# The clamp of a state space model's decays on ScalarE (Relu) or on VectorE

## The chip, the cores and the metric

One core of one Trainium2 chip runs the whole program. The metric is the device time of one execution in microseconds (us). Five engines work side by side, each on its own list of instructions and in that list's order: TensorE (PE in the profile, its weight loads PEld), VectorE (DVE), ScalarE (ACT), GpSimd (POOL) and SyncE (SP, which here only starts DMAs). They meet through semaphores: an instruction may wait until another engine has counted one up, and everything behind it on its own engine waits with it.

## The reference, cut to what matters

The program is two hybrid layers and then two attention layers on 256 tokens of width 1024, all in float32. A hybrid layer has a feed-forward part, a mixer and a second feed-forward part. The mixer holds a gated delta rule and a Mamba-2 state space model with 32 heads in 4 groups, computed in 2 chunks of 128 tokens. The lines that bear on the change:

```python
a_cum = jnp.cumsum(log_a, axis=2)
seg = a_cum[:, :, :, None] - a_cum[:, :, None, :]
decay = jnp.where(causal, jnp.exp(jnp.where(causal, seg, 0.0)), 0.0)
cb = jnp.einsum("bclgn,bcsgn->bclsg", Cc, Bc)
y_diag = jnp.einsum("bclsg,bclsgh,bcsghp->bclghp", cb, decay, xdt)
```

`seg` is at most 0 where the mask `causal` holds. The kernel computes exp(min(seg, 0)) everywhere and masks `cb` instead, which gives the same product. That min is the clamp.

## The kernel before, in words

All weight products are done in three passes (L703 to L705): each block of weights, 128 x 1024 numbers, is split into a rounded part (`w_hi`, a cast on ScalarE, L535) and a remainder (`w_lo`, a subtraction on VectorE or GpSimd, L544), and TensorE multiplies high by high, high by low and low by high. ScalarE and VectorE are two blocks ahead of TensorE (AHEAD = 2), in a ring of four buffers.

The state space model runs in the stage mix_c of each hybrid layer: `ssm_groups` walks over the 4 groups, and for each group over two sides of 4 heads; so there are 16 sides in the program. Each function (`pe_ssm`, `act_ssm`, `dve_ssm`, `pool_ssm`) is a generator cut in steps by `yield`; step after step, side 0 and then side 1 emit their instructions, then the tail of the group before (its norm). Between the steps every engine emits its share of 16 weight blocks of the stage: on TensorE two quarters of a block, 12 matmuls, per step.

For one side the work is, in the order of data:

- ScalarE takes exp of the cumulated sums (`ea`, L1696, 128x512), which TensorE's state matmul and GpSimd's `cs` (L1764) need.
- VectorE clamps: 8 instructions of 128x128 (L1719), one for each of 4 heads and 2 chunks, compute min(row - column, 0) into `ssm_w`.
- ScalarE takes exp of the 128x1024 result (`dec`, L1698).
- VectorE, behind the clamps, computes `xd` (L1726, twice), `bt` (L1731), `cb` (L1732) and `xe` (L1736) from what TensorE turned; then, once both sides have these, `w` = decay times `cb` (L1741, 128x1024).
- TensorE's state matmul (L1630) waits for `xe` and `ea`; ScalarE copies its result (L1706). Then 12 matmuls of weights, then the output `y` of the side (L1640, L1645), which waits for `w`, `cs` and the state's copy.
- VectorE adds the skip (L1750) and gates (L1756). The tail squares on ScalarE (L1777), sums on TensorE (L1817), takes the root on ScalarE (L1782, L1785), scales on VectorE (L1799), casts (L1789) and subtracts (L1804).

On ScalarE both sides' `ea` and `dec` stand ahead of both state copies. The square of a group and the cast of a block stand ahead of the next group's first `ea`.

Of the kernel before, what the change touches and what calls it, by code (L numbers as in the profile page):

```python
# [9 lines left out]
ALU = mybir.AluOpType  # L10
FN = mybir.ActivationFunctionType
AX_X = mybir.AxisListType.X

P = 128
S = 256
# [8 lines left out]
SI, SG, SH, SP, SN = 2048, 4, 32, 64, 128  # L24
# [123 lines left out]
def wide(mask, n, width=P):  # L148
    return mask.unsqueeze(1).to_broadcast([P, n, width])


def tile(i):
    return slice(i * P, i * P + P)
# [38 lines left out]
class Kernel:  # L192
    def __init__(self, nc, ctx, io):
# [32 lines left out]
        self.delta = [tuple(line(f"delta{side}_{e}", steps) for e, steps in (  # L226
            ("pe", DELTA_PE), ("act", DELTA_ACT), ("dve", DELTA_DVE), ("pool", DELTA_POOL))) for side in range(2)]
        self.ssm = [tuple(line(f"ssm{side}_{e}", steps) for e, steps in (
            ("pe", ("cb", "turned", "state", "y")), ("act", ("ea", "dec", "state")),
            ("dve", ("clamped", "xd", "bt", "cb", "xe", "w", "skip", "z")), ("pool", ("cs",)))) for side in range(2)]  # L230
        self.tail_act, self.tail_pe = line("tail_act", ("sq", "ln", "rs", "hi")), line("tail_pe", ("sum",))
        self.tail_dve = line("tail_dve", ("scaled", "lo"))
        self.merge_dve = line("merge_dve", ("s0", "s1", "s2", "s3", "d0", "both0", "lo0", "d1", "both1", "lo1", "d2",
# [939 lines left out]
def scol(k, what, t, h, n=1):  # L1173
    at = (2 * ("dt", "ac", "te").index(what) + t) * SH + h
    return k.cols[:, at:at + n]
# [426 lines left out]
HN = HG // 2  # L1602


def per_head(a):
    return a.rearrange("p (h s) -> p h s", h=HN)
# [74 lines left out]
def act_rows_in(k, l, g):  # L1681

    first = l * SH + g * HG
    k.nc.scalar.wait_ge(k.rows_out, 16 * (l + 1))
    k.nc.scalar.dma_start(k.spread[g % 2][:, :].rearrange("p (h s) -> p h s", h=HG),
                          k.io["rows"][first:first + HG, :].unsqueeze(0).to_broadcast([P, HG, S])).then_inc(
                              k.rows_in[g % 2], 16)


def act_ssm(k, r, g, side):  # L1690
    nc, (pe, act, dve, pool), b = k.nc, k.ssm[side], Heads(k, g, side)
    yield
    nc.scalar.wait_ge(b.ac_in, 16 * (r // 2 + 1))
    if r:
        nc.scalar.wait_ge(pe.sem, pe.on(r - 1, "y"))
    nc.scalar.activation(per_head(b.cs), per_head(b.ac)[:, :, P:S], FN.Exp).then_inc(act.sem, act.one(r, "ea"))  # L1696
    nc.scalar.wait_ge(dve.sem, dve.on(r, "clamped"))
    nc.scalar.activation(b.w, b.w, FN.Exp).then_inc(act.sem, act.one(r, "dec"))  # L1698
    if side == 1 and g + 2 < SG:
        for pe, act, dve, pool in k.ssm:  # L1700
            nc.scalar.wait_ge(act.sem, act.on(r, "ea"))
            nc.scalar.wait_ge(dve.sem, dve.on(r, "clamped"))
        act_rows_in(k, r // SG, g + 2)
    yield
    nc.scalar.wait_ge(pe.sem, pe.on(r, "state"))
    nc.scalar.copy(b.state, b.bank(0)[:, 0:S]).then_inc(act.sem, act.one(r, "state"))  # L1706
    yield
    yield
    yield


def dve_ssm(k, r, g, side):
    nc, (pe, act, dve, pool), b = k.nc, k.ssm[side], Heads(k, g, side)
    yield
    nc.vector.wait_ge(b.ac_in, 16 * (r // 2 + 1))
    for h in range(HN):
        for t in range(2):
            o = slice(h * S + t * P, h * S + t * P + P)
            ins = nc.vector.tensor_scalar(b.w[:, o], b.ac[:, o], scol(k, "ac", t, b.h0 + h), 0.0, ALU.subtract,  # L1719
                                          ALU.min)  # L1720
    ins.then_inc(dve.sem, dve.one(r, "clamped"))
    nc.vector.wait_ge(pe.sem, pe.on(r, "turned"))
    over = lambda a: a.unsqueeze(2).to_broadcast([P, HN, SP])
    for t in range(2):
        c = slice(t * S, t * S + S)
        ins = nc.vector.tensor_tensor(per_head(b.xd[:, c]), per_head(b.xt_p[:, c]), over(scol(k, "dt", t, b.h0, HN)),  # L1726
                                      ALU.mult)
        if t == 0:
            continue
        ins.then_inc(dve.sem, dve.one(r, "xd"))  # L1730
    nc.vector.tensor_copy(b.bt, b.cb_p[:, tile(2)]).then_inc(dve.sem, dve.one(r, "bt"))  # L1731
    nc.vector.tensor_tensor(b.cb.rearrange("p (t l) -> p t l", t=2),  # L1732
                            b.cb_p[:, 0:2 * P].rearrange("p (t l) -> p t l", t=2), wide(con1(k, "causal"), 2),
                            ALU.mult).then_inc(dve.sem, dve.one(r, "cb"))
    nc.vector.wait_ge(dve.sem, dve.on(r, "xd"))
    nc.vector.tensor_tensor(per_head(b.xe), per_head(b.xd[:, 0:S]), over(scol(k, "te", 0, b.h0, HN)),  # L1736
                            ALU.mult).then_inc(dve.sem, dve.one(r, "xe"))
    yield
    nc.vector.wait_ge(act.sem, act.on(r, "dec"))
    nc.vector.wait_ge(dve.sem, dve.on(r, "cb"))  # L1740
    nc.vector.tensor_tensor(per_head(b.w), per_head(b.w), b.cb.unsqueeze(1).to_broadcast([P, HN, S]),  # L1741
                            ALU.mult).then_inc(dve.sem, dve.one(r, "w"))
    yield
    yield
    yield
    nc.vector.wait_ge(pe.sem, pe.on(r, "y"))
    if r:
        nc.vector.wait_ge(k.tail_dve.sem, k.tail_dve.on(r - 1, "scaled"))
    for c in range(2):
        ins = nc.vector.scalar_tensor_tensor(b.y[:, c, :], k.xbc[:, b.c0 + c, :], par1(k, "ssm_d", b.c0 + c),  # L1750
                                             b.y_p[:, c * S:c * S + S], ALU.mult, ALU.add)
    ins.then_inc(dve.sem, dve.one(r, "skip"))
    nc.vector.wait_ge(dve.sem, dve.on(r, "skip"))
    if g == 0:
        nc.vector.wait_ge(k.unit_act.sem, k.unit_act.on(r // SG * NPLAIN + (SI + DH * DK) // 256 - 1, "out"))
    nc.vector.tensor_tensor(b.y, b.y, k.z[:, b.c0:b.c0 + 2, :], ALU.mult).then_inc(dve.sem, dve.one(r, "z"))  # L1756
# [132 lines left out]
def act_mixer1(k, w, l):  # L1889
    w.behind.append(act_pre_rs(k, 3 * l + 1))  # L1890
    act_stream(k, w, f"mix_a{l}")
    w.settle()
    k.nc.scalar.preload_act_table_set(LN_EXP)
    act_beside(k, w, f"mix_z{l}", act_delta_all(k, l), 1, beside_delta)
    for g in range(2):
        act_rows_in(k, l, g)
    act_stream(k, w, f"mix_b{l}", act_late(k, w, f"mix_z{l}", k.z, FN.Silu, 2))
    w.settle()
    k.nc.scalar.preload_act_table_set(LN_EXP)
    act_beside(k, w, f"mix_c{l}", ssm_groups(act_ssm, act_tail, k, l), 2, beside_heads)  # L1900
    act_stream(k, w, f"branch_s{l}", act_late(k, w, f"mix_c{l}", k.gates, FN.Sigmoid, 1))
    for part in ("branch_d", "mix_out"):
        act_stream(k, w, f"{part}{l}")


def dve_mixer1(k, w, l, n):
    w.behind.append(dve_pre_rs(k, n))
    dve_stream(k, w, f"mix_a{l}")
    w.settle()
    k.nc.vector.wait_ge(k.rows_out, 16 * (l + 1))  # L1910
    dve_beside(k, w, f"mix_z{l}", dve_delta_all(k, l), 1, beside_delta)
    dve_stream(k, w, f"mix_b{l}")
# [970 lines left out]
```

## Time and profile before

| what | value |
|---|---|
| time, median of 3 runs | 2620.87 us (2616.07 to 2622.11) |
| profiled execution: its own time | 2623.18 us |
| its span in the profile | 2621.6 us |
| TensorE busy | 2405.8 us, 92% of the span |
| VectorE busy | 1642.1 us, 63% |
| ScalarE busy | 1279.2 us, 49% |
| GpSimd busy | 335.0 us, 13% |
| mean granted TensorE clock | 0.947 of full speed |

The span is the time between the first and the last instruction; the execution's own time has a little more around it. A busy share is a mean over stages with different limits: here nearly all stages keep TensorE full, and the stages in which it waits are short.

### The profile page before, as it was taken

What the parts mean: (1) busy time and instruction counts of PE and PEld (TensorE: products, weight loads), DVE (VectorE), ACT (ScalarE), POOL (GpSimd) and SP (SyncE); (2) the same over time, 40 slices, a digit from 0 to 9 for tenths busy, and PEclk for the clock granted to TensorE, in tenths of its full rate; (3) what the DMA queues carried; (4) which work ended last, traced back from release to release, by engine and by line L of the source; (5) the groups of instructions that cost most, each with busy time, mean ns of one, the idle gap of its engine ahead of it and who ended that gap; (6) DMA issues with size and microseconds to landing.
All of it is one profiled execution on the core that took longest, in us unless ns stands there. A gap on an engine that the chain in (4) does not pass through costs nothing.

```text
span 2621.6 us, 50185 instructions
## 1 busy us (share of the span) xinstructions
PE 2405.8 (92%) x21244; PEld 2325.7 (89%) x21244; DVE 1642.1 (63%) x2542; ACT 1279.2 (49%) x1876; POOL 335.0 (13%) x182
## 2 busy tenths in 40 slices
PE   8998989977999999999799869999889899878998
PEld 8998878976999999989689769999877899867997
DVE  6655655676676566556556775766555775565774
ACT  5446533543554454465336435544434664435653
POOL 0003312410000000033114200000000340001420
PEclk9999989988999999999899979999997999978998
DMA  6655611641556565557116525666541566422663
GB/s 212 184 181 160 181 34 66 189 149 57 185 181 188 180 192 185 185 146 204 39 32 203 153 68 170 190 191 199 157 123 49 153 195 185 131 73 72 196 187 109
DMA packets 393884, 388.93 MB, mean 148 GB/s; under 512 B 25447, under 2 KB 390973, under 8 KB 392381
## 3 DMA queue, kind: packets, MB, share of 16 engines
q1 hardware_dynamic: 390128, 371.45, 46.7%
q10 hardware_dynamic: 3532, 14.28, 1.6%
q8 instruction: 168, 2.75, 0.4%
q14 instruction: 56, 0.45, 0.0%
HBM read 384.46 MB, written 1.17 MB: 147 GB/s over the span
## 4 chain that ended last, share of the span: by engine, by line
PE 74%; DVE 15%; ACT 7%; issue 3%; DMA 1%; POOL 0%; ACTq 0%; SPq 0%; DVEq 0%
PE psum L703 21%; PE psum L704 21%; PE psum L705 21%; DVE w_lo L544 3%; ACT w_hi L535 3%; PE psum L1305 3%; DVE psum L950 2%; DVE ssm_w L1719 1%; ACT psum L929 1%; PE psum L1640 1%; PE psum L2463 1%; PE psum L1817 1%; DVE pad L938 1%; PE psum L1370 1%; PE psum L1365 1%
## 5 line engine op out<-in xcount | busy, mean ns | idle before, releaser
L703 PE MATMUL psum<-x_hi,w_hi 128*128 128x256 f32 (+1 forms) x3936 | 1130.1, 287 | 50.7 <-DVE x_lo L779 27.3
L544 DVE TENSOR_TENSOR w_lo<-raw,w_hi 128x1024 fp32r<-128x1024 f32 (+2 forms) x610 | 729.4, 1204 | 633.6 <-ACT w_hi L535 631.6
L704 PE MATMUL psum<-x_lo,w_hi 128*128 128x256 f32 (+1 forms) x3936 | 1113.1, 283 | 0.0
L705 PE MATMUL psum<-x_hi,w_lo 128*128 128x256 f32 (+1 forms) x3936 | 1112.6, 283 | 0.0
L535 ACT CAST w_hi<-raw 128x1024 fp32r<-128x1024 f32 x720 | 722.5, 1024 | 328.6 <-PE psum L705 308.1
L703 PEld LDWEIGHTS psum<-x_hi,w_hi 128*128 128x128 f32 (+1 forms) x3936 | 757.9, 193 | 63.5 <-issue 37.9
L704 PEld LDWEIGHTS psum<-x_lo,w_hi 128*128 128x128 f32 (+1 forms) x3936 | 755.2, 192 | 2.8 <-issue 1.0
L705 PEld LDWEIGHTS psum<-x_hi,w_lo 128*128 128x128 f32 (+1 forms) x3936 | 755.7, 192 | 0.4
L544 POOL TENSOR_TENSOR w_lo<-raw,w_hi 128x1024 fp32r<-128x1024 f32 x110 | 272.2, 2475 | 1812.1 <-ACT w_hi L535 1812.1
L703 PE MATMUL psum<-hid_hi,w_hi 128*128 128x256 f32 x1056 | 295.8, 280 | 0.7 <-DVE hid_lo L2636 0.7
L704 PE MATMUL psum<-hid_lo,w_hi 128*128 128x256 f32 x1056 | 295.7, 280 | 0.0
L705 PE MATMUL psum<-hid_hi,w_lo 128*128 128x256 f32 x1056 | 295.7, 280 | 0.0
L704 PEld LDWEIGHTS psum<-hid_lo,w_hi 128*128 128x128 f32 x1056 | 200.1, 190 | 0.0
L703 PEld LDWEIGHTS psum<-hid_hi,w_hi 128*128 128x128 f32 x1056 | 199.1, 189 | 1.1 <-issue 1.1
L705 PEld LDWEIGHTS psum<-hid_hi,w_lo 128*128 128x128 f32 x1056 | 199.0, 188 | 0.0
L950 DVE SCALAR_TENSOR_TENSOR psum<-pad,pv,psum 128x256 f32<-128x256 f32 x288 | 117.1, 481 | 6.4 <-ACT psum L929 6.4
L885 ACT CAST hid_hi<-up 128x512 fp32r<-128x512 f32 x44 | 27.3, 621 | 139.4 <-DVE up L908 139.4
L876 ACT ACTIVATE gate<-gate 128x512 f32<-128x512 f32 x44 | 27.8, 632 | 109.5 <-DVE gate L895 109.5
L977 ACT ACTIVATE qkv<-psum 128x512 f32<-128x512 f32 x48 | 28.7, 598 | 101.6 <-DVE psum L950 101.5
L950 DVE SCALAR_TENSOR_TENSOR psum<-pads,pv,psum 128x256 f32<-128x256 f32 x176 | 72.7, 482 | 0.0
L703 PE MATMUL psum<-ys_hi,w_hi 128*128 128x256 f32 x256 | 71.0, 277 | 0.0
L704 PE MATMUL psum<-ys_lo,w_hi 128*128 128x256 f32 x256 | 70.8, 277 | 0.0
(320 smaller groups left out, 2959.4 us busy)
## 6 DMA issues: line engine op xcount, KB each, us to landing
raw<-in_w_in SPq DMA_DIRECT2D x448, 256.0 KB, 3.1
raw<-in_ffn_w_in SPq DMA_DIRECT2D x352, 256.0 KB, 3.4
raw<-in_ffn_w_out SPq DMA_DIRECT2D x176, 256.0 KB, 3.2
raw<-in_w_up SPq DMA_DIRECT2D x176, 256.0 KB, 3.3
raw<-in_w_down SPq DMA_DIRECT2D x88, 256.0 KB, 3.1
raw<-in_ssm_w_branch SPq DMA_DIRECT2D x64, 256.0 KB, 3.2
ssm_spread<-row_scratch ACTq DMA_DIRECT2D x8, 1024.0 KB, 5.0
raw<-in_dn_w_branch SPq DMA_DIRECT2D x32, 256.0 KB, 3.1
```

Source lines behind the costliest of these rows:

```text
L535: nc.scalar.copy(k.hi[b % RING][:, 0:n], k.raw[b % RING][:, 0:n]).then_inc(k.hi_made, 1)
L544: eng.tensor_tensor(k.lo[b % RING][:, 0:n], k.raw[b % RING][:, 0:n], k.hi[b % RING][:, 0:n].bitcast(F32), ALU.subtract).then_inc(k.lo_made ...
L703: nc.tensor.matmul(out, wh, xh, start=start, stop=False, skip_group_check=True)
L704: nc.tensor.matmul(out, wh, xl, start=False, stop=False, skip_group_check=True)
L705: return nc.tensor.matmul(out, wl, xh, start=False, stop=stop, skip_group_check=True)
L876: nc.scalar.activation(g, g, FN.Silu).then_inc(a.sem, a.one(n, "gate"))
L885: nc.scalar.copy(flat(k.hid_h[:, two(i), :]), k.ub[:, n % 2, :]).then_inc(a.sem, a.one(n, "hi"))
L929: nc.scalar.activation(acc[:, j, :], pad[:, j, taps - 1:taps - 1 + S], FN.Identity, scale=weight(j, taps - 1), bias=bias(j) if bias else 0 ...
L938: nc.vector.tensor_tensor(pad[:, :, taps - 1:taps - 1 + S], pair(k.bank(u.bank)), k.rs(), ALU.mult).then_inc(d.sem, d.one(n, "pad"))
L950: nc.vector.scalar_tensor_tensor(acc[:, j, :], pad[:, j, t:t + S], weight(j, t), acc[:, j, :], ALU.mult, ALU.add).then_inc(d.sem, d.one(n, ...
L977: nc.scalar.activation(flat(dst[:, c:c + 2, :]), acc, FN.Silu).then_inc(k.silu_act.sem, k.silu_act.one(n, "out"))
L1305: ins = nc.tensor.matmul(out[half(a), square(i)], lhs(i, a), rhs(i, a), start=True, stop=True, skip_group_check=True)
```

## The change

The 8 clamps of a side leave VectorE. ScalarE computes max(column - row, 0) as a Relu with scale -1 and the column as bias, 8 instructions of 128x128, waits for the last of them, and takes exp with scale -1. The semaphore step "clamped" of VectorE becomes "gaps" of ScalarE. Before the first group of a layer ScalarE waits for the columns ("cols"), which VectorE had in its own order; VectorE no longer waits for the rows' DMA. The DMA that refills the rows' buffer waits for "gaps" of both sides.

```diff
+    if g == 0:
+        nc.scalar.wait_ge(k.small_dve.sem, k.small_dve.on(r // SG, "cols"))
...
     nc.scalar.activation(per_head(b.cs), per_head(b.ac)[:, :, P:S], FN.Exp).then_inc(act.sem, act.one(r, "ea"))
-    nc.scalar.wait_ge(dve.sem, dve.on(r, "clamped"))
-    nc.scalar.activation(b.w, b.w, FN.Exp).then_inc(act.sem, act.one(r, "dec"))
+    for h in range(HN):
+        for t in range(2):
+            o = slice(h * S + t * P, h * S + t * P + P)
+            ins = nc.scalar.activation(b.w[:, o], b.ac[:, o], FN.Relu, scale=-1.0, bias=scol(k, "ac", t, b.h0 + h))
+    ins.then_inc(act.sem, act.one(r, "gaps"))
+    nc.scalar.wait_ge(act.sem, act.on(r, "gaps"))
+    nc.scalar.activation(b.w, b.w, FN.Exp, scale=-1.0).then_inc(act.sem, act.one(r, "dec"))
     if side == 1 and g + 2 < SG:
         for pe, act, dve, pool in k.ssm:
-            nc.scalar.wait_ge(act.sem, act.on(r, "ea"))
-            nc.scalar.wait_ge(dve.sem, dve.on(r, "clamped"))
+            nc.scalar.wait_ge(act.sem, act.on(r, "gaps"))
         act_rows_in(k, r // SG, g + 2)
...
 def dve_ssm(k, r, g, side):
     nc, (pe, act, dve, pool), b = k.nc, k.ssm[side], Heads(k, g, side)
     yield
-    nc.vector.wait_ge(b.ac_in, 16 * (r // 2 + 1))
-    for h in range(HN):
-        for t in range(2):
-            o = slice(h * S + t * P, h * S + t * P + P)
-            ins = nc.vector.tensor_scalar(b.w[:, o], b.ac[:, o], scol(k, "ac", t, b.h0 + h), 0.0, ALU.subtract,
-                                          ALU.min)
-    ins.then_inc(dve.sem, dve.one(r, "clamped"))
     nc.vector.wait_ge(pe.sem, pe.on(r, "turned"))
```

ScalarE in the third group of the first layer, before, from the square of the group ahead to the state copies (`ssm_spread` holds the rows, `gate` is the buffer of the state):

```order
L1777 ACTIVATE tmp<-tmp 128x1024 [waits tail_dve,ssm1_dve,ssm0_dve]
L535 CAST w_hi_66<-raw_62 128x1024 [waits mm_done,raw0_landed]
L1696 ACTIVATE ssm_cs<-ssm_spread_103 128x512 [waits ssm0_pe,ssm_rows0_in]
L1698 ACTIVATE ssm_w<-ssm_w 128x1024 [waits ssm0_dve]
L1696 ACTIVATE ssm_cs<-ssm_spread_103 128x512 [waits ssm1_pe,ssm_rows0_in]
L1698 ACTIVATE ssm_w<-ssm_w 128x1024 [waits ssm1_dve]
L1706 COPY gate<-psum 128x256 [waits ssm0_pe]
L1706 COPY gate<-psum 128x256 [waits ssm1_pe]
```

and the same place now (lines behind the change have moved: L1696 is L1698, L1698 is L1705):

```order
L1776 ACTIVATE tmp<-tmp 128x1024 [waits tail_dve,ssm1_dve,ssm0_dve]
L535 CAST w_hi_66<-raw_62 128x1024 [waits mm_done,raw0_landed]
L1698 ACTIVATE ssm_cs<-ssm_spread_103 128x512 [waits ssm0_pe,ssm_rows0_in]
L1702 ACTIVATE ssm_w<-ssm_spread_103,cols 128x128 x8
L1705 ACTIVATE ssm_w<-ssm_w 128x1024 [waits ssm0_act]
L1698 ACTIVATE ssm_cs<-ssm_spread_103 128x512 [waits ssm1_pe,ssm_rows0_in]
L1702 ACTIVATE ssm_w<-ssm_spread_103,cols 128x128 x8
L1705 ACTIVATE ssm_w<-ssm_w 128x1024 [waits ssm1_act]
L1712 COPY gate<-psum 128x256 [waits ssm0_pe]
L1712 COPY gate<-psum 128x256 [waits ssm1_pe]
```

Eight instructions per side stand between `ea` and `dec`, side 1's `ea` stands behind side 0's Relus, and `dec` waits for ScalarE itself. VectorE at the same place, before, from the last subtraction of a weight block to the first `w`:

```order
L544 TENSOR_TENSOR w_lo_70<-raw_62,w_hi_66 128x1024 [waits hi_made]
L1719 TENSOR_SCALAR ssm_w<-ssm_spread_103,cols 128x128 [waits ssm_rows0_in]
L1719 TENSOR_SCALAR ssm_w<-ssm_spread_103,cols 128x128 x7
L1726 TENSOR_TENSOR ssm_xd<-psum,cols 128x256 [waits ssm0_pe]
L1726 TENSOR_TENSOR ssm_xd<-psum,cols 128x256
L1731 COPY ssm_bt<-psum 128x128
L1732 TENSOR_TENSOR ssm_cb<-psum,con_74 128x256
L1736 TENSOR_TENSOR ssm_xe<-ssm_xd,cols 128x256 [waits ssm0_dve]
L1719 TENSOR_SCALAR ssm_w<-ssm_spread_103,cols 128x128 [waits ssm_rows0_in]
L1719 TENSOR_SCALAR ssm_w<-ssm_spread_103,cols 128x128 x7
L1726 TENSOR_TENSOR ssm_xd<-psum,cols 128x256 [waits ssm1_pe]
```

and now, from the same subtraction to both `w` (L1726 is L1725 now, L1741 is L1740):

```order
L544 TENSOR_TENSOR w_lo_70<-raw_62,w_hi_66 128x1024 [waits hi_made]
L1725 TENSOR_TENSOR ssm_xd<-psum,cols 128x256 [waits ssm0_pe]
L1725 TENSOR_TENSOR ssm_xd<-psum,cols 128x256
L1730 COPY ssm_bt<-psum 128x128
L1731 TENSOR_TENSOR ssm_cb<-psum,con_74 128x256
L1735 TENSOR_TENSOR ssm_xe<-ssm_xd,cols 128x256 [waits ssm0_dve]
L1725 TENSOR_TENSOR ssm_xd<-psum,cols 128x256 [waits ssm1_pe]
...
L1740 TENSOR_TENSOR ssm_w<-ssm_w,ssm_cb 128x1024 [waits ssm0_dve,ssm0_act]
L1740 TENSOR_TENSOR ssm_w<-ssm_w,ssm_cb 128x1024 [waits ssm1_dve,ssm1_act]
```

The clamps are gone from VectorE's list; nothing else on VectorE, TensorE, GpSimd or SyncE has changed its place. ScalarE's list holds 42 loads of activation tables before and 42 now.

## Rows read from the trace of the kernel before

**Rows 1.** TensorE's waits, whole span: us in total, times, longest.

```profile
PE psum L1630 <- DVE ssm_xe L1736: 52.5, 16, 5.3
```

**Rows 2.** Chain that ended last, 540 to 680 us, shares by line.

```profile
by line: DVE ssm_w L1719 13.9%; issue 8.2%; PE psum L703 6.4%; PE psum L704 6.3%; PE psum L705 6.1%; DVE w_lo L544 6.1%; PE psum L1640 6.1%; PE psum L1817 5.6%; DVE tmp L1750 4.6%; DVE ssm_xd L1726 3.8%; ACT w_hi L535 3.7%; DVE tmp L1799 3.
```

**Rows 3.** Busy us of PE, PEld, DVE, ACT, POOL; PEclk, DMA share, GB/s.

```profile
594.00:622.00 28.00, 18.62 (x150) 16.59 (x150) 21.01 (x44) 9.62 (x13) 3.12 (x2) 0.82 0.20 57
680.00:760.00 80.00, 80.00 (x692) 79.95 (x690) 51.09 (x59) 38.66 (x49) 0.00 (x0) 1.00 0.61 190
```

**Rows 4.** Timeline of VectorE, third group: start us, us, instruction, [idle before].

```profile
606.26 2.65 DVE L1719 TENSOR_SCALAR ssm_w<-ssm_spread,cols 128x128 f32<-128x128 f32 x8
608.83 0.74 DVE L1726 TENSOR_TENSOR ssm_xd<-psum,cols 128x256 f32<-128x256 f32 x2
...
610.03 0.41 DVE L1736 TENSOR_TENSOR ssm_xe<-ssm_xd,cols 128x256 f32<-128x256 f32 x1
...
614.46 2.35 DVE L1741 TENSOR_TENSOR ssm_w<-ssm_w,ssm_cb 128x1024 f32<-128x1024 f32 x2
```

**Rows 5.** Timeline of ScalarE, third group.

```profile
604.99 0.63 ACT L1696 ACTIVATE ssm_cs<-ssm_spread 128x512 f32<-128x512 f32 x1
608.95 1.06 ACT L1698 ACTIVATE ssm_w<-ssm_w 128x1024 f32<-128x1024 f32 x1 [3.33 <-DVE ssm_w L1719]
609.91 0.61 ACT L1696 ACTIVATE ssm_cs<-ssm_spread 128x512 f32<-128x512 f32 x1
613.05 1.06 ACT L1698 ACTIVATE ssm_w<-ssm_w 128x1024 f32<-128x1024 f32 x1 [2.53 <-DVE ssm_w L1719]
614.01 0.35 ACT L1706 COPY gate<-psum 128x256 f32<-128x256 f32 x1
```

**Rows 6.** Timeline of TensorE, second, third and fourth group.

```profile
592.42 1.99 PE L1817 MATMUL psum<-tmp,ones 128*128 128x256 f32 x8
...
614.60 1.22 PE L1630 MATMUL psum<-ssm_xe,ssm_bt 128*128 128x256 f32 x2 [2.88 <-DVE ssm_xe L1736]
...
618.00 0.66 PE L1640 MATMUL psum<-ssm_w,ssm_xd 128*64 128x128 f32 x8
...
620.77 1.99 PE L1817 MATMUL psum<-tmp,ones 128*128 128x256 f32 x8
...
642.37 1.22 PE L1630 MATMUL psum<-ssm_xe,ssm_bt 128*128 128x256 f32 x2 [2.88 <-DVE ssm_xe L1736]
...
646.08 1.12 PE L1640 MATMUL psum<-ssm_w,ssm_xd 128*64 128x128 f32 x8
...
649.91 1.99 PE L1817 MATMUL psum<-tmp,ones 128*128 128x256 f32 x8
```

**Rows 7.** Timeline of ScalarE: first `ea` of the first, second and fourth group.

```profile
554.72 0.63 ACT L1696 ACTIVATE ssm_cs<-ssm_spread 128x512 f32<-128x512 f32 x1
...
575.76 0.62 ACT L1696 ACTIVATE ssm_cs<-ssm_spread 128x512 f32<-128x512 f32 x1
...
632.75 0.62 ACT L1696 ACTIVATE ssm_cs<-ssm_spread 128x512 f32<-128x512 f32 x1
```

**Rows 8.** Timeline of ScalarE elsewhere: two activations with a column as bias.

```profile
226.13 0.69 ACT L1089 ACTIVATE heads_ssm<-heads_ssm 32x128 f32<-32x128 f32 x2 [3.65 <-DVE heads_ssm L1131]
```

**Rows 9.** Groups by line: ScalarE, engine op out<-in xcount | busy us, mean ns.

```profile
L929 ACT ACTIVATE psum<-pad,pv 128x256 f32<-128x256 f32 x96 | 46.4, 514 | 31.1 <-DVE pad L938 28.1
...
L822 ACT ACT_TABLE_LOAD x10 | 12.8, 1283 | 0.2
...
L1089 ACT ACTIVATE heads_ssm<-heads_ssm 32x128 f32<-32x128 f32 x4 | 1.4, 394 | 7.1 <-DVE heads_ssm L1131 7.1
```

**Rows 10.** Timeline of VectorE, end of the first group.

```profile
567.33 2.36 DVE L544 TENSOR_TENSOR w_lo<-raw,w_hi 128x1024 fp32r<-128x1024 f32 x2 [0.39 <-ACT w_hi L535]
569.61 0.69 DVE L1051 TENSOR_TENSOR gates<-psum,rs 128x512 f32<-128x512 f32 x1
570.65 0.87 DVE L1750 SCALAR_TENSOR_TENSOR tmp<-qkv,pv,psum 128x256 f32<-128x256 f32 x2 [0.36 <-PE psum L1645]
```

More of the change, by code:

```diff
@@ L228, in __init__ @@
         self.ssm = [tuple(line(f"ssm{side}_{e}", steps) for e, steps in (
-            ("pe", ("cb", "turned", "state", "y")), ("act", ("ea", "dec", "state")),
-            ("dve", ("clamped", "xd", "bt", "cb", "xe", "w", "skip", "z")), ("pool", ("cs",)))) for side in range(2)]
+            ("pe", ("cb", "turned", "state", "y")), ("act", ("ea", "gaps", "dec", "state")),
+            ("dve", ("xd", "bt", "cb", "xe", "w", "skip", "z")), ("pool", ("cs",)))) for side in range(2)]
         self.tail_act, self.tail_pe = line("tail_act", ("sq", "ln", "rs", "hi")), line("tail_pe", ("sum",))
```

## The prediction, made before the changed kernel ran

> **What bounds the kernel now.** I read the waits of TensorE first, since TensorE is busy for 92% of the span. The longest entry of the whole span is the state matmul waiting for `xe` of VectorE, 52.5 us in 16 waits, one per side of the state space model [rows 1]. The chain that ended last, in the first layer's mix_c, then tells what VectorE did in that time: the clamps (L1719) are the largest part of it, 13.9% of 140 us, so 19.5 us in one layer [rows 2]. The windows show the limits: in the third group TensorE is busy for 18.6 of 28 us at a granted clock of 0.82, while after mix_c it is busy for 80 of 80 us at 1.00 [rows 3]. So time won in mix_c is not won back by anything behind it: behind it TensorE's own work sets the pace.
>
> The timelines show the order within a group. ScalarE starts `ea` at 604.99, then sits until VectorE's clamps are done, twice (3.33 and 2.53 us) [rows 5]. VectorE needs 2.57 us for 8 clamps (606.26 to 608.83), 1.61 us from `xd` to the end of `xe`, and the same 4.1 us again for side 1, and both `w` come last, 614.46 to 616.81 [rows 4]. TensorE runs side 1's state matmul at 614.60 and reaches the output `y` at 618.00 [rows 6]. From `ea` to `y` this takes 13.01 us, and VectorE is the engine that is late in nearly all of it.
>
> **The change, part by part.** Removed: 128 clamps, 16 x 2.57 = 41 us of VectorE, all of it in front of an `xe` for which TensorE waits. Added: 128 Relus on ScalarE, in front of the exp. The trace has no Relu. The nearest row has the same form, 128 columns, scale -1 and a column as bias: 394 ns for one [rows 9], 0.69 us for two in a row [rows 8], so the second comes 0.296 us after the first. I take this: 8 Relus need 7 x 0.296 + 0.394 = 2.47 us. The upper bound from the same row is no overlap at all, 0.394 each; beyond it lies the 128x256 activation with two columns, 0.514 [rows 9]. Below, I take nothing off: TensorE's own chain is then as late (next paragraph).
>
> The path of one group, from the start of its first `ea` (time 0), on ScalarE: in these rows an instruction begins about 0.10 us before the end of the one ahead (exp at 608.95 for 1.06, next at 609.91). `ea` 0 to 0.63; Relus 0.53 to 3.00; exp 3.04 to 4.10, since it waits for the last Relu; side 1's `ea` 4.00 to 4.63; Relus 4.53 to 7.00; exp 7.04 to 8.10; state copies from 8.00, the first ends at 8.35 (0.35 for one) [rows 5]. `y` of side 0 can begin at 8.4. The state copy stays behind side 1's exp, so that this order on ScalarE, and no longer VectorE, sets `y`. Queued behind the new Relus are those copies, the next weight cast, and later the square and the root of the tail; the cast would be ready for TensorE a group ahead, and the root waits for TensorE's sums anyway.
>
> What is late next is close to it. VectorE: `xd` starts where the clamps started, 1.27 us after `ea`; `xe` is done at 1.27 + 1.61 = 2.9, side 1's 1.53 later (1.61 less 0.08 of overlap), at 4.4; TensorE's state matmul of side 1 waits for its `ea` until 4.68; from there to `y` it takes 3.40 us (614.60 to 618.00) or, with a lower clock, 3.71 (642.37 to 646.08) [rows 6]: 8.1 to 8.4. `w` of side 1 is done at 8.10 + 1.2 = 9.3, before its half of `y` begins at about 9.8. I put `y` at 8.5, in the fourth group at 8.6, where VectorE has a `gates` (0.6 us) ahead of `xd` [rows 10]. The length of `y` I leave as it is, by group: 2.77 us in the third (618.00 to 620.77), 3.83 in the fourth (646.08 to 649.91), where the clock is lower, and their mean, 3.3, in the second [rows 6].
>
> The sum, from `ea` to the end of `y` (the start of L1817) [rows 6, 7]:
> - Second group: 592.42 - 575.76 = 16.66 before, 8.5 + 3.3 = 11.8 now: 4.8 won.
> - Third: 620.77 - 604.99 = 15.78 before, 8.5 + 2.77 = 11.3 now: 4.5.
> - Fourth: 649.91 - 632.75 = 17.16 before, 8.6 + 3.83 = 12.4 now: 4.7.
> - First: here no tail stands between, and VectorE becomes the bound. `w` of side 1 ends at 9.4, then 0.39 us of waiting for the cast as before, two subtractions 2.28, a `gates` 0.6 (0.69 less the overlap): the skip of side 0 starts at 12.7. From there to the next `ea` the trace has 575.76 - 570.65 = 5.11 us [rows 7, 10], so 17.8 against 575.76 - 554.72 = 21.04 before: 3.2 won.
>
> From the end of `y` to the next group's `ea` nothing changes: TensorE sums, ScalarE takes the root, VectorE scales, each long free by then. So a layer wins 17.2 us and both win 34.4. The profiled execution took 2623.18 us in all, its span 2621.6; less 34.4 that is 2588.8. The median of the runs is 2.3 us lower, so I predict 2587 us.
>
> At nothing I cost four edits. The wait for "cols" at a layer's first group: the columns were written before the delta rule, and VectorE's list had passed them. The wait of `dec` for ScalarE's own Relus costs 0.04 us, which is in the path. The rows' DMA is issued behind "gaps" of both sides, at 7 of the path, and its buffer is needed two groups later, over 30 us away; if that cover went, a group would wait for its landing. GpSimd's `cs` starts at the end of `ea` as before and for side 1 would be ready at about 6.
>
> By the rows of this case the two engines are about equal at this size: 0.32 us a clamp on VectorE (2.57 by 8), 0.296 from one like activation to the next on ScalarE [rows 4, 8]. The Trainium skill, page "ScalarE: Activation LUTs", section "Rules for kernel authors", speaks against the change: relu, max and min belong on VectorE, which is faster per element. By that rule the change would lose, with the time of the first rival; by the rows it does not depend on which engine is quicker at one clamp, since VectorE was late and ScalarE idle.
>
> **The rivals.**
> 1. *ScalarE is the slower place for it: slower than before.* ScalarE then works in series what two engines shared: `ea`, Relus, exp, for both sides, ahead of the copies. Each 0.1 us more per Relu adds 16 x 0.1 = 1.6 us to a group's path, 12.8 in all. The gain of 34.4 is gone at 0.27 us more, so at 0.565 us from one Relu to the next. At 0.63, the length of the 128x512 `ea` [rows 5], the time would be 2620.9 + 8 = 2629. For it: two engines become one in series. Against it: 0.394 [rows 9] and even 0.514 for a larger form lie under that point. A table switch before Relus and exp would do the same: 32 loads of 1.283 us [rows 9] are 41 us, hence 2620.9 - 34.4 + 41 = 2628; but the list holds 42 loads before and after, so none is added. The Trainium skill ("ScalarE: Activation LUTs", section "Table sets: the hidden batching unit") says that relu is in every set, which agrees.
> 2. *Relus do not overlap: a smaller gain.* At 0.394 us each a group's path is 1.57 us longer, 12.5 us in all: 2599. With one more wait of 0.9 us per group (a cast or a subtraction that has become late, as TensorE reaches its blocks earlier): 2606. For it: a pair is all that the rows show of overlap. Against it: casts and exps overlap in these timelines as well.
> 3. *The clamps were hidden: no change, 2621.* If `y` waited for something else that ends at 13 anyway, taking VectorE's work away would move nothing. For it: `cs`, the copies and TensorE's own 12 matmuls lie in the same stretch. Against it: ScalarE's 3.33 and 2.53 us and TensorE's 52.5 are waits for this very work [rows 1, 5].
>
> **How the numbers follow.** The forecast gets 0.74, rival 2 gets 0.16, rival 1 gets 0.05, rival 3 gets 0.05. The likeliest case by itself spans 2580 (every `y` at the short 2.77 us and nothing in its way) to 2599 (no overlap). The range 2579 to 2606 takes in rival 2 and leaves out the other two, a tenth, and some of the ends. A measurement of this kernel can tell about 0.2%, 5 us, from no change. So faster 0.90, same 0.05, slower 0.05.
>
> **What would show it right or wrong.** In the changed profile: the wait of the state matmul for `xe` falls from 52.5 us to under 20; 8 Relus take about 2.5 us; from a group's first `ea` to its `y` it is about 8.5 us instead of 13; `y` begins right after the first state copy; the second to fourth groups take 4.5 us less, the first 3.2; behind mix_c nothing changes its length. It is wrong if Relus take over 0.4 us each, if `y` begins well after the state copy, or if the time from `y` to the next `ea` grows.

## The result, and the profile after

| | before | changed |
|---|---|---|
| time, median of 4 runs each | 2618.47 us (2611.50 to 2622.11) | 2575.40 us (2574.57 to 2577.96) |
| profiled execution, its span | 2621.6 us | 2576.4 us |
| mean granted TensorE clock | 0.947 | 0.957 |
| mix_c of the first layer | 111.06 us | 91.91 us |
| mix_c of the second layer | 111.2 us | 91.6 us |

The ratio is 0.9845, with a 95% interval of 0.983 to 0.986: faster by 1.5%, 43 us. The forecast was 2587 us, 34.4 us less than before; the time lies 3.6 us under the low end of the range. Here and below mix_c runs from the start of a layer's first turning matmul (L1618) to the start of the sums of its last tail (L1816 now). Of the 45.2 us between the two spans, 38.7 lie in the two mix_c stages.

The waits of TensorE in the changed kernel (us in total, times, longest) answer [rows 1]:

```profile
PE psum L1630 <- DVE ssm_xe L1735: 19.3, 14, 3.3
...
PE psum L1640 <- ACT gate L1712: 4.0, 3, 1.5
...
PE psum L1630 <- ACT ssm_cs L1698: 2.2, 2, 1.1
```

The wait for `xe` has gone from 52.5 to 19.3 us, and what has come in its place is small: 4.0 us in all, in 3 of the 8 groups, for the state copy that the forecast put last.

The windows of the changed kernel have the columns of [rows 3]: start and end, length, busy time (and instructions) of TensorE, its weight loads, VectorE, ScalarE and GpSimd, granted clock, DMA share, GB/s. They are mix_c of the first layer, its third group, the `y` of that group, and the stretch behind mix_c.

```profile
556.24:648.15 91.91, 75.45 (x629) 68.65 (x629) 65.33 (x107) 58.19 (x117) 13.81 (x8) 0.93 0.34 104
590.50:614.30 23.80, 18.61 (x152) 16.78 (x151) 15.96 (x28) 14.20 (x29) 3.83 (x2) 0.93 0.23 69
610.00:612.77 2.77, 2.77 (x48) 2.60 (x48) 2.52 (x3) 1.08 (x2) 0.00 (x0) 1.00 0.00 0
648.15:746.60 98.45, 98.27 (x840) 97.81 (x841) 65.28 (x75) 53.18 (x66) 0.00 (x0) 1.00 0.61 188
```

The same stage before, and the `y` of its fourth group:

```profile
550.62:661.68 111.06, 80.09 (x628) 72.58 (x628) 81.26 (x171) 39.86 (x53) 12.90 (x8) 0.83 0.28 86
...
646.08:649.91 3.83, 3.83 (x50) 3.66 (x49) 0.12 (x1) 0.00 (x0) 0.00 (x0) 0.71 0.41 137
```

Read the stage in two parts. TensorE is idle for 111.06 - 80.09 = 30.97 us before and 91.91 - 75.45 = 16.46 us after: 14.5 us less waiting. And it is busy for 4.6 us less with the same matmuls (628 and 629 in the records), at a granted clock of 0.93 instead of 0.83. In the second layer the two parts are 12.1 and 7.4 us; over both, TensorE waits for 26.6 us less and is busy for 12.1 us less. The third group shows it in small: the same 18.6 us of busy TensorE, in 23.80 us instead of 28.00 [rows 3]. Behind mix_c TensorE is full as before, and nothing is paid back there.

ScalarE in the third group of the changed kernel answers [rows 5]; the whole path of the forecast stands in it:

```profile
601.61 0.62 ACT L1698 ACTIVATE ssm_cs<-ssm_spread 128x512 f32<-128x512 f32 x1
602.14 2.43 ACT L1702 ACTIVATE ssm_w<-ssm_spread,cols 128x128 f32<-128x128 f32 x8
604.60 1.06 ACT L1705 ACTIVATE ssm_w<-ssm_w 128x1024 f32<-128x1024 f32 x1
605.56 0.61 ACT L1698 ACTIVATE ssm_cs<-ssm_spread 128x512 f32<-128x512 f32 x1
606.08 2.43 ACT L1702 ACTIVATE ssm_w<-ssm_spread,cols 128x128 f32<-128x128 f32 x8
608.54 1.06 ACT L1705 ACTIVATE ssm_w<-ssm_w 128x1024 f32<-128x1024 f32 x1
609.51 0.62 ACT L1712 COPY gate<-psum 128x256 f32<-128x256 f32 x2
```

No row has idle time ahead of it: ScalarE works through from `ea` to the copies, where it sat for 3.33 and 2.53 us before. The group of Relus, over the span, has this row (least, median, greatest ns):

```profile
L1702 ACT ACTIVATE ssm_w<-ssm_spread,cols x128: 384/387/394, 560.9 to 1536.1; 128x128 f32<-128x128 f32 x128
```

A Relu takes 387 ns and 8 take 2.43 us, so one follows the other by (2.43 - 0.387) / 7 = 0.292 us. The Trainium skill, page "ScalarE: Activation LUTs", section "What ACT_TABLE_LOAD costs", gives about 280 ns and 0.833 ns per element for an activation with a column as bias, and an overlap of about 93 ns; for 128 columns that is an estimate of 387 and 294 ns, and the trace agrees.

TensorE in the second, third and fourth group of the changed kernel answers [rows 6]:

```profile
586.26 0.66 PE L1640 MATMUL psum<-ssm_w,ssm_xd 128*64 128x128 f32 x8 [1.25 <-ACT gate L1712]
...
604.54 0.70 PE L1630 MATMUL psum<-ssm_xe,ssm_bt 128*128 128x256 f32 x2 [2.68 <-DVE ssm_xe L1735]
...
606.32 1.09 PE L1630 MATMUL psum<-ssm_xe,ssm_bt 128*128 128x256 f32 x2 [1.08 <-ACT ssm_cs L1698]
...
610.00 0.66 PE L1640 MATMUL psum<-ssm_w,ssm_xd 128*64 128x128 f32 x8
...
633.52 0.74 PE L1640 MATMUL psum<-ssm_w,ssm_xd 128*64 128x128 f32 x8
...
636.37 1.99 PE L1816 MATMUL psum<-tmp,ones 128*128 128x256 f32 x8
```

In the second group `y` waits 1.25 us for the state copy. In the third the copy ends at about 609.86 and TensorE's own 12 matmuls, which began behind the state matmul of 606.32, reach `y` at 610.00: the two paths tie. In the fourth the copy ends at 633.00 and `y` begins 0.52 us behind it: there TensorE's own chain is the later one. By group of the first layer, from the first `ea` (577.84, 601.61, 624.75; the first group's is 560.35) to the start of the sums (589.03, 612.77, 636.37):

| group | before | forecast | measured | of it `ea` to `y` | `y` |
|---|---|---|---|---|---|
| first, to the next `ea` | 21.04 | 17.8 | 17.49 | | |
| second | 16.66 | 11.8 | 11.19 | 8.42 | 2.77 |
| third | 15.78 | 11.3 | 11.16 | 8.39 | 2.77 |
| fourth | 17.16 | 12.4 | 11.62 | 8.77 | 2.85 |

From the end of `y` to the next `ea` it takes 12.58 and 11.98 us, against 12.57 and 11.98 before [rows 6, 7 for 592.42 and 620.77].

### The profile page after: what moved, and what is told of

Its sections match the earlier page's. It is cut to its first block and busy times, and to the rows that moved or that the text cites. A ratio compares the mean times of both kernels' runs of the same rounds, so it can differ in the third digit from the quotient of the medians.

```text
span 2576.4 us, 50183 instructions
## 1 busy us (share of the span) xinstructions
PE 2384.7 (93%) x21244; PEld 2304.9 (89%) x21244; DVE 1610.2 (62%) x2414; ACT 1315.8 (51%) x2004; POOL 336.5 (13%) x182
```

## The experiments

Theory: a group's time was VectorE's clamps in front of `xe`; with them gone, ScalarE's chain and TensorE's chain (state matmul, 12 matmuls, `y`) end close to each other, at 8.4 us behind `ea`, and a TensorE that idles less also gets a higher clock. Rivals: the gain comes from ScalarE's new order or from elsewhere and not from the clamps; or ScalarE alone is now the bound, so that more could be had from it. Times are medians; the ratio is to runs of the kernel before on the same chip, with a 95% interval; mix_c is for the first and the second layer.

| kernel | time, us | ratio to before | mix_c, us |
|---|---|---|---|
| before, again | 2613.51 (2603.56 to 2625.14) | 0.9984 (0.9967 to 1.0) | 109.2, 110.5 |
| changed, again | 2579.62 (2572.27 to 2581.81) | 0.9853 (0.9833 to 0.9872) | 91.7, 93.3 |
| clamps back on VectorE too | 2617.38 (2609.21 to 2623.74) | 0.9999 (0.9983 to 1.0015) | 110.8, 111.2 |
| no clamp | 2575.93 (2573.00 to 2580.87) | 0.9844 (0.9824 to 0.9865) | 91.4, 90.8 |
| Relus twice | 2624.26 (2612.79 to 2626.55) | 1.0020 (1.0005 to 1.0035) | 113.4, 116.0 |
| 6 matmuls ahead of `y` | 2581.33 (2577.78 to 2592.11) | 0.9880 (0.9859 to 0.9901) | 96.2, 95.8 |
| 6 ahead, clamps split | 2577.94 (2575.85 to 2583.45) | 0.9866 (0.9846 to 0.9885) | 90.7, 92.8 |
| 18 ahead of `y` | 2575.42 (2570.37 to 2581.90) | 0.9844 (0.9821 to 0.9868) | 92.5, 92.9 |
| clamps split | 2574.26 (2572.02 to 2577.06) | 0.9838 (0.9815 to 0.9861) | 91.5, 91.4 |
| 18 ahead, clamps split | 2574.75 (2571.36 to 2581.15) | 0.9843 (0.9821 to 0.9866) | 92.4, 92.6 |

**Both kernels again**, unedited.

> The changed kernel once more, for its time and for a second profile. Theory A (path): the gain lies inside mix_c, where a layer's stretch from the first turning matmul to the last sum of the tail went from 111.1 and 111.2 us to 91.9 and 91.6 us, 38.8 us in all; the rest of the 45.2 us between the two spans (6.4 us) is difference between executions. Then mix_c takes 91.7 +- 0.5 us twice again, the time is 2575 +- 4 us, and stretches that the change doesn't touch (the last 168.4 against 162.7 us, the delta rule 48.8 against 52.4) come out either way. Theory B (more than the path): VectorE and the clock help outside mix_c too; then those stretches repeat at 162.7 and 52.4.

> The kernel before, timed against itself, for a second profile. Theory A: ratio 1.000 within 0.2%, mix_c 111 us twice, and the untouched stretches differ from the first profile's by some us in either direction (the last one anywhere from 162 to 169 us). Theory B: the untouched stretches repeat (168.4 us, 48.8 us), so that their difference belongs to the change.

Beside the changed kernel stand 23 runs of the one before, with a median of 2617.57 us and a spread from 2606.22 to 2625.95. The gain is 38 us. The expectation for the changed kernel missed in two places: 2579.62 us is above 2575 +- 4, and mix_c of the second layer is 93.3 us and not 91.7 +- 0.5. The windows of mix_c in the two new profiles, the kernel before and then the changed one:

```profile
550.44:659.66 109.22, 78.37 (x629) 71.04 (x629) 81.17 (x171) 39.91 (x53) 12.89 (x8) 0.84 0.28 87
1472.34:1582.88 110.54, 78.95 (x628) 71.90 (x629) 81.17 (x171) 39.92 (x53) 12.90 (x8) 0.86 0.28 86
...
551.77:643.50 91.73, 74.05 (x628) 67.77 (x628) 64.26 (x107) 58.31 (x117) 14.90 (x8) 0.94 0.34 104
1457.62:1550.94 93.32, 75.19 (x628) 68.44 (x628) 64.25 (x107) 58.29 (x117) 14.90 (x8) 0.93 0.33 102
```

Between them mix_c differs by 219.8 - 185.1 = 34.7 us. TensorE waits for 26.6 us less, as in the first pair of profiles; it is busy for 8.1 us less, where the first pair has 12.1. So the path repeats, and the part that goes with the clock differs from execution to execution. The kernel before alone moves by 20 us over these 23 executions; the base of the forecast, 2620.87, was a median of three.

**The clamps back on VectorE**, beside the Relus, into a spare tile: VectorE's work is restored, and with it the wait of the rows' DMA for VectorE.

```diff
+            nc.scalar.wait_ge(dve.sem, dve.on(r, "xd"))
         act_rows_in(k, r // SG, g + 2)
...
     nc, (pe, act, dve, pool), b = k.nc, k.ssm[side], Heads(k, g, side)
     yield
+    nc.vector.wait_ge(b.ac_in, 16 * (r // 2 + 1))
+    if side:
+        nc.vector.wait_ge(k.ssm[0][2].sem, k.ssm[0][2].on(r, "xe"))
+    spare = flat(k.ub[:, :, :])
+    for h in range(HN):
+        for t in range(2):
+            o, i = slice(h * S + t * P, h * S + t * P + P), 2 * h + t
+            nc.vector.tensor_scalar(spare[:, i * P:i * P + P], b.ac[:, o], scol(k, "ac", t, b.h0 + h), 0.0,
+                                    ALU.subtract, ALU.min)
     nc.vector.wait_ge(pe.sem, pe.on(r, "turned"))
```

> ScalarE keeps the Relus, and VectorE computes the clamps as well, at their old place ahead of xd, into a buffer that nobody reads. Theory A: VectorE's path is back, side 1's xe is done at 1.3 + 2 x 4.1 = 9.6 us after ea, y begins at 13.0 to 13.4, mix_c takes 111 us again and the time is 2614 to 2622 us; TensorE waits for xe about 52 us again and its clock falls again. Rival (the exp on ScalarE waited for VectorE, and that wait alone was the loss): ScalarE doesn't wait any more, so the time stays near 2576 us.

The whole gain is gone, and TensorE's wait is back:

```profile
PE psum L1630 <- DVE ssm_xe L1745: 51.3, 16, 6.1
```

ScalarE here has the changed kernel's order, Relus and all; so the gain is VectorE's work in front of `xe`, some 40 us of clamps before, and nothing that ScalarE does otherwise.

What these 40 us consist of shows in three rows, a clamp and GpSimd's `cs` of the kernel before, and side 1's clamps of this kernel (all in the third group):

```profile
606.26 1.28 DVE L1719 TENSOR_SCALAR ssm_w<-ssm_spread,cols 128x128 f32<-128x128 f32 x1
...
605.69 1.77 POOL L1764 TENSOR_TENSOR ssm_cs<-ssm_cs,qkv 128x512 f32<-128x512 f32 x1 [22.94 <-ACT ssm_cs L1696]
...
610.00 1.66 DVE L1729 TENSOR_SCALAR up<-ssm_spread,cols 128x128 f32<-128x128 f32 x8
```

In the kernel before, one clamp of each side takes 0.69 to 1.31 us and the other seven 0.27 us each; the long one meets GpSimd's `cs` and ends 0.08 us behind it, on all 16 sides. The waiting in it is 13.8 us in all. Where no `cs` meets them, as on side 1 here, 8 clamps take 1.66 us, one 0.20 us after the other. This kernel is therefore not the old one in every part: since side 1's `ea` comes earlier, `cs` of side 1 meets side 0's `xe` (1.15 us instead of 0.41 in the third group) and no longer side 1's clamps, and side 1's `xe` ends 9.48 us behind `ea`, against 9.55 before. Whether part of the gain could be had with the clamps on VectorE and `cs` at another time was not tried.

**No clamp.** This kernel leaves the subtraction and the clamp out and takes exp of the bare rows. The rows' DMA waits for "dec" instead of "gaps".

```diff
-    for h in range(HN):
-        for t in range(2):
-            o = slice(h * S + t * P, h * S + t * P + P)
-            ins = nc.scalar.activation(b.w[:, o], b.ac[:, o], FN.Relu, scale=-1.0, bias=scol(k, "ac", t, b.h0 + h))
-    ins.then_inc(act.sem, act.one(r, "gaps"))
-    nc.scalar.wait_ge(act.sem, act.on(r, "gaps"))
-    nc.scalar.activation(b.w, b.w, FN.Exp, scale=-1.0).then_inc(act.sem, act.one(r, "dec"))
+    nc.scalar.activation(b.w, b.ac, FN.Exp).then_inc(act.sem, act.one(r, "dec"))
```

> No Relus and no clamps: exp reads the rows as they are (the subtraction of the column and the clamp are left out). Theory A: ScalarE's path ends at about 3.8 us instead of 8.4, but TensorE's own, from side 1's state matmul (4.5) over 12 matmuls to y, ends at 7.9 to 8.1, so y comes 0.4 us earlier per group: 3 us in all, 2572 us. Rival (the 128 Relus cost their 37 us on the path): 4.5 us less per group, 2540 us.

It is as fast as the changed kernel, within the intervals: leaving out 128 Relus gains nothing in sum, where 0.4 us per group were expected. By group it is gains against losses. In the first layer the first group is 2.5 us and the second 0.8 us shorter than in the changed kernel, the third 1.9 us and the fourth 0.9 us longer. ScalarE's chain is shorter by 2 x 2.4 us per group, so another chain sets the time there, and the timelines of VectorE and then GpSimd in the third group (first `ea` at 596.63) show that this chain got longer:

```profile
597.90 0.75 DVE L1719 TENSOR_TENSOR ssm_xd<-psum,cols 128x256 f32<-128x256 f32 x2
...
599.09 1.53 DVE L1729 TENSOR_TENSOR ssm_xe<-ssm_xd,cols 128x256 f32<-128x256 f32 x1
...
601.73 0.41 DVE L1729 TENSOR_TENSOR ssm_xe<-ssm_xd,cols 128x256 f32<-128x256 f32 x1
```

```profile
597.33 3.00 POOL L1757 TENSOR_TENSOR ssm_cs<-ssm_cs,qkv 128x512 f32<-128x512 f32 x2 [19.92 <-ACT ssm_cs L1698]
```

With both `ea` early, GpSimd computes `cs` of both sides in one stretch, 597.33 to 600.33, and side 0's `xe` beside it takes 1.53 us instead of 0.41. In the second and fourth group of that layer it takes 0.98 and 0.93. Each of these `xe` ends 0.28 to 0.29 us behind the end of `cs`: it is held until that is done. So side 0's state matmul comes 4.04 us behind `ea` (at 600.67) instead of 2.93, and `y` at 605.91, 9.28 behind it; that `y` then takes 3.77 us. In the changed kernel all 16 `xe` lie between 413 and 418 ns. The Trainium skill, page "GPSIMD Engine Reference", section "1. Specifications", says that GpSimd shares its SBUF interfaces with VectorE and contends with VectorE instructions of two SBUF inputs; `xe` is one, and the trace agrees.

**The Relus twice**, the first eight into a spare tile.

```diff
-    for h in range(HN):
-        for t in range(2):
-            o = slice(h * S + t * P, h * S + t * P + P)
-            ins = nc.scalar.activation(b.w[:, o], b.ac[:, o], FN.Relu, scale=-1.0, bias=scol(k, "ac", t, b.h0 + h))
+    spare = flat(k.ub[:, :, :])
+    for out in (spare, b.w):
+        for h in range(HN):
+            for t in range(2):
+                o, i = ...
+                ins = nc.scalar.activation(out[:, i], b.ac[:, o], FN.Relu, scale=-1.0,
+                                           bias=scol(k, "ac", t, b.h0 + h))
```

> Every Relu twice, the first time into a buffer that nobody reads: the price of a Relu per clamp goes from 0.291 to 0.58 us, just over the 0.565 at which the prediction put the end of the gain. Theory A: each side's path on ScalarE is 2.33 us longer, y begins at 13.0 us after ea instead of 8.4, 4.66 us per group, 37 us in all: 2612 us, near the kernel before. Rival (ScalarE has idle time to hide them, TensorE sets y): under 10 us more, below 2586 us.

All of the gain is lost: 16 Relus per side, twice the 0.292 us for each clamp, is where the first rival put its point (0.565 us). The time was expected at 2612 us and is 12 us more. TensorE's waits name the two places on ScalarE's chain now:

```profile
PE psum L1640 <- ACT gate L1715: 23.4, 8, 4.0
...
PE psum L1630 <- ACT ssm_cs L1698: 21.1, 8, 3.4
...
PE psum L1630 <- DVE ssm_xe L1738: 13.5, 6, 3.3
```

So ScalarE's chain has no slack left: the second 128 Relus cost (229.4 - 183.6) / 128 = 0.36 us each, above their 0.292. The trace has both parts of these 45.8 us. `y` begins 13.06 to 13.10 us behind `ea` in all 8 groups, 36.8 us later in sum than in the changed kernel; and in the second to fourth groups `y` itself is 9.1 us longer in sum, 4.39 to 5.32 us in five of the six. The `y` of the two fourth groups:

```profile
642.78:645.55 2.77, 2.77 (x49) 2.60 (x49) 2.07 (x2) 1.07 (x2) 0.00 (x0) 1.00 0.00 0
1571.14:1576.46 5.32, 5.31 (x48) 4.99 (x48) 2.08 (x2) 1.08 (x2) 0.00 (x0) 0.50 0.30 98
```

Right ahead of both TensorE was idle for 2.27 us, waiting for the state copy; one runs at a granted clock of 1.00, the other at 0.50.

**Fewer matmuls ahead of `y`.** Six of the 12 weight matmuls between state matmul and `y` go behind `y`. If ScalarE's copy is what `y` waits for, nothing changes; if TensorE's own chain is, `y` comes earlier.

```diff
 def beside_heads(i):
-    return 2
+    return (2, 2, 1, 3, 2, 2)[i % 6]
```

> The changed kernel with 6 instead of 12 matmuls of weights between the state matmuls and y, and 18 instead of 12 behind y; ScalarE and VectorE keep their order. Theory A: y waits for ScalarE's state copy at 8.4 us, so it doesn't matter: 2575 us within 3. Rival (TensorE's own chain sets y): 6 matmuls of 0.11 to 0.21 us less per group, 0.7 to 1.3 us, so 6 to 10 us less in all, 2565 to 2570 us.

Both missed: mix_c is 2.5 to 4.6 us longer per layer than in the two profiles of the changed kernel (91.6 to 93.3), and the median is above both of theirs, though the intervals touch. TensorE in the third group (first `ea` at 594.90), and behind it the start of `y` in the second group:

```profile
601.68 0.41 PE L705 MATMUL psum<-x_hi,w_lo 128*128 128x256 f32 x1
603.30 1.12 PE L1640 MATMUL psum<-ssm_w,ssm_xd 128*64 128x128 f32 x8 [1.21 <-ACT gate L1712]
...
607.17 1.09 PE L1640 MATMUL psum<-ssm_w,ssm_xd 128*64 128x128 f32 x8
...
608.62 0.80 PE L1816 MATMUL psum<-tmp,ones 128*128 128x256 f32 x1
...
579.57 0.66 PE L1640 MATMUL psum<-ssm_w,ssm_xd 128*64 128x128 f32 x8 [1.90 <-ACT gate L1712]
```

and the windows, of the third group from `ea` to `y` and of `y` itself, and of `y` in the second group:

```profile
594.90:603.30 8.40, 3.44 (x13) 2.42 (x12) 5.78 (x13) 8.34 (x23) 3.82 (x2) 0.75 0.21 62
603.30:608.60 5.30, 5.29 (x48) 4.99 (x48) 2.68 (x3) 1.08 (x2) 0.00 (x0) 0.50 0.32 99
...
579.57:582.34 2.77, 2.77 (x49) 2.60 (x49) 2.07 (x2) 1.07 (x2) 0.00 (x0) 1.00 0.83 337
```

`y` begins at 8.40, as in the changed kernel (8.39), so ScalarE's copy holds it there. But the same 48 matmuls that take 2.77 us at a granted clock of 1.00 now take 5.30 at 0.50, which is the 1.2 GHz level: TensorE idled 1.21 us right ahead of `y` and was busy for 3.44 of the 8.40 us before it. In the second group TensorE idled even longer ahead of `y`, for 1.90 us, and `y` took 2.77 us at 1.00. So idle time of TensorE can cost more than itself, by the matmuls behind it, but the idle time right ahead of `y` alone does not decide it; what does is not shown. The Trainium skill, page "TensorE: Matmul & The Clock Gate", section "HAM oscillation — how this bites in real kernels", describes a loop whose matmuls start at the lower clock in every round, each time behind a wait for a DMA; here six of the eight `y` ran longer than 2.9 us, and those of both second groups did not.

**Shorter ScalarE chain, and more matmuls ahead of `y`.** Half of side 1's clamps go back to VectorE, behind its last `xe`, with that half's exp apart; with 6, 12 or 18 matmuls ahead of `y`, and 18 without the split. The last lines of the cut are those of 18; with 6 they are as above, and with 12 they are unchanged.

```diff
+    mine = HN // 2 if side else HN
+    for h in range(mine):
...
+    if side:
+        half = mine * S
+        nc.scalar.activation(b.w[:, 0:half], b.w[:, 0:half], FN.Exp, scale=-1.0)
+        nc.scalar.wait_ge(k.part_dve.sem, k.part_dve.on(r, "clamped"))
+        nc.scalar.activation(b.w[:, half:], b.w[:, half:], FN.Exp).then_inc(act.sem, act.one(r, "dec"))
...
+        ins.then_inc(k.part_dve.sem, k.part_dve.one(r, "clamped"))
...
 def beside_heads(i):
-    return 2
+    return (2, 2, 3, 1, 2, 2)[i % 6]
```

> As the one with 6 matmuls ahead of y, and half of side 1's clamps (2 of 4 heads) back on VectorE, but behind xe, where VectorE waits for ScalarE anyway. Theory A: ScalarE's path is 4 Relus shorter (1.16 us), side 1's exp runs in two halves (0.1 us more), so the state copy ends at about 7.3 us instead of 8.4 and y follows: 1.1 us per group, 8 to 9 us in all: 2566 us, below both kernels. Rival (TensorE's own chain sets y): no better than the one with 6 matmuls alone.

> The changed kernel with 18 instead of 12 matmuls of weights between the state matmuls and y, and 6 instead of 12 behind y (the opposite of the one with 6); ScalarE and VectorE keep their order. With 6, y still began 8.40 us after ea in the third group, but TensorE had idled ahead of it and the granted clock was at its lower level: that y took 5.3 us (603.30 to 608.62) instead of 2.8, and mix_c 97.6 and 97.2 us instead of 91.8. Theory C (TensorE's idle time ahead of y sets the clock in y, and with it y's length): 18 matmuls fill the gap, y begins at 8.4 to 8.6 us, no y is longer than 3 us, mix_c takes 91 us or a little less: 2575 us, 0 to 3 us below the changed kernel. Rival (it is the count ahead of y that matters, by TensorE's own chain): 6 matmuls more ahead of y, 0.7 to 1.3 us per group, 6 to 10 us more.

> The changed kernel with half of side 1's clamps (2 of 4 heads) back on VectorE, behind xe, and the 12 matmuls ahead of y left as they are. With 6 matmuls this split shortened mix_c from 97.6 and 97.2 to 92.1 and 94.2 us. Theories A and C together: the state copy ends at 7.3 us, TensorE's own chain at 7.9 to 8.1 becomes the bound, y at 8.0 instead of 8.4 and without idle time ahead of it, so at the full clock: 0.4 to 0.8 us per group, 3 to 6 us in all: 2571 to 2574 us. Rival (the split only made up for what the 6 matmuls had spoilt): no change, 2577 us.

> The split together with 18 matmuls ahead of y. TensorE's own chain, 18 matmuls at 0.11 us behind side 1's state matmul at 4.7, ends at 7.5 at the full clock and 8.9 at the lower one, ScalarE's at 7.3. Theory C: the clock stays up, y at 7.5 to 8.2: 0.3 to 0.9 us per group, 2 to 7 us below the changed kernel, as the split alone or a little better. Rival (the count ahead of y matters): y at 8.6 to 9.0, 2 to 5 us slower than the split alone.

The gains that were expected of the split, up to 9 us, did not come. None of the four differs from the changed kernel by more than the intervals leave open; the lowest median, 2574.26 us for the split alone, has no advantage that can be told. The split with 12 matmuls shows why, in ScalarE's third group (first `ea` at 595.76):

```profile
602.07 0.61 ACT L1711 ACTIVATE ssm_w<-ssm_w 128x512 f32<-128x512 f32 x1
602.59 0.63 ACT L1720 COPY gate<-psum 128x256 f32<-128x256 f32 x2
```

and in TensorE's:

```profile
600.48 1.19 PE L1631 MATMUL psum<-ssm_xe,ssm_bt 128*128 128x256 f32 x2 [0.56 <-ACT ssm_cs L1699]
604.16 1.08 PE L1641 MATMUL psum<-ssm_w,ssm_xd 128*64 128x128 f32 x8
...
607.35 1.99 PE L1832 MATMUL psum<-tmp,ones 128*128 128x256 f32 x8
```

The copies begin 6.83 us behind `ea` instead of 7.90, and still `y` begins at 8.40: now the 12 matmuls behind the state matmul hold it alone. That is so in the third group of either layer. In the second, where TensorE had waited, `y` comes at 8.00 instead of 8.42; in the fourth of the first layer it stays at 8.77, behind the same 12 matmuls. With the split and 6 ahead, `y` begins at 7.39 (601.03, first `ea` at 593.64), but takes 3.58 us (to 604.61): 1.0 us is won and 0.8 of it lost again in `y`. With 18 ahead and no split, `y` is at the short length in all three groups, 2.77 us (604.39 to 607.16 in the third), but begins 8.74 us behind `ea` (595.65). All 12 `y` of the second to fourth groups in the two kernels with 18 take 2.77 us, and begin up to 9.55 us behind `ea`. Each of the three trades one of the two chains for the other.

## Why the prediction was right, and where it was not

The mechanism and the signs stand. What it named:

1. *The wait for `xe` falls from 52.5 to under 20 us*: 19.3. That the clamps were this wait is shown by putting them back (51.3 us, ratio 0.9999). The third rival, clamps that were hidden, falls with it.
2. *8 Relus in 2.47 us*: 2.43. The second rival, no overlap, falls: 0.292 us from one to the next.
3. *ScalarE too slow for it*: 0.292 against a point of 0.565, and with twice the Relus the gain is gone. One reading here was wrong: the 0.32 us of a clamp on VectorE are a mean with the one that waits for GpSimd in it; without that it is 0.20 us, so the two engines are not about equal, and VectorE is the quicker one. As a price for one clamp the rule that relu, max and min belong on VectorE (the Trainium skill, "ScalarE: Activation LUTs", "Rules for kernel authors") agrees with this; for the kernel's time the measurement decides, 1.5% faster on ScalarE, since VectorE was late and ScalarE idle.
4. *`y` 8.5 us behind `ea`, 8.6 in the fourth group, with ScalarE's and TensorE's chains near each other*: 8.42, 8.39 and 8.77. In the third group the tie is shown from both sides: cutting ScalarE's chain or TensorE's alone left `y` at 8.40. In the second ScalarE's chain is the later one and in the fourth TensorE's, where `y` begins 0.52 us behind the state copy and not right after it.
5. *Nothing changes from the end of `y` to the next `ea`, nor behind mix_c*: 12.58 and 11.98 us; and behind mix_c TensorE is busy for 98.27 of 98.45 us.

The step that failed is this one: "The length of `y` I leave as it is, by group". Measured are 2.77, 2.77 and 2.85 us in place of 3.3, 2.77 and 3.83, 1.5 us per layer; `y` began 0.1 earlier in the second and third group and 0.2 later in the fourth, and the first group was 0.3 shorter. In the first pair of profiles the first layer's gain is thus 19.2 us and not 17.2 (forecast groups against measured ones in the table above); in the two stages it is 38.7 and not 34.4. The sum took the waiting away and kept the clock at which the matmuls behind it run: 12.1 of the 38.7 us are less busy time for the same matmuls, at a granted clock of 0.93 and 0.96 instead of 0.83.

The size of this term differs between executions. In the second pair of profiles it is 8.1 us; the changed kernel's second layer there has a `y` of 3.60 us in the third group and of 3.38 in the fourth, and the kernel before has 2.77 us in the fourth group of its first layer, where the first profile had 3.83. The 34.7 us of that pair meet the forecast's 34.4 in part by luck: of the six `y`, four are shorter than it put them and one is longer. Which `y` run at the lower clock was not found out.

The rest of the miss is the base and what differs between executions. The gain was taken off 2620.87, the median of three runs; three later series of the same kernel have 2617.57 (23 runs), 2616.41 (14) and 2616.51 (9). With 38.7 off 2617.57 it is 2578.9; the changed kernel's second series has 2579.62, within the range, and its first 2575.40. The range's low end, 2579, had no room for a base that is itself uncertain by 3 us; the remaining 3.5 us of the first series are not explained.

Of the 45.2 us between the two profiled spans 6.5 lie outside mix_c; between the second two it is 0.7 of 35.4. These are differences between executions and not of the change: the last 1349 matmuls of the program took 168.4 and 166.2 us in the two profiles of the kernel before, 162.7 and 163.9 in those of the changed one, and 162.6 in the kernel with the clamps back, which is as slow as the one before. What sets them was not looked for and stays open.

## What to carry to other kernels

When one engine keeps TensorE waiting and another idles beside it, moving work pays even where the receiver is slower at it (0.20 us a clamp on VectorE, 0.292 on ScalarE here); count the receiver's chain up to the point where it takes over, and expect the next chain close behind. Look at single instructions before taking a mean as a price: here one clamp in eight was waiting for another engine. Where waits of TensorE go, the matmuls behind them can run at a higher clock, so let the range reach from their length at the lower clock to that at the higher one; here that was 8 to 12 us of a gain of 35 to 39. Take the base from many runs, or widen the range by what they spread.

## What the runs showed that was not expected

- Taking matmuls out from in front of a wait made mix_c longer by 2.5 to 4.6 us per layer (96.2 and 95.8 against 91.6 to 93.3): in the third group 48 matmuls took 5.30 us at 0.50 instead of 2.77 at 1.00.
- Some VectorE instructions that met GpSimd's `cs` ended only when it was done: the clamp, 1.28 us instead of 0.27 and 0.08 behind it, and the product `xe`, up to 1.53 us instead of 0.41 and 0.28 behind it. In the kernel without clamps, side 1's earlier `ea` made side 0's `xe` later in this way.
- One kernel's executions spread over 20 us (2606 to 2626), where the 95% interval of a ratio here is some 4 to 6 us to either side.
